# Seven block products from tile 4 on in place of tile 2, two tiles split earlier, and one load moved ahead of two stores

**Profile.** How to read it: one execution, slowest core, us unless ns; L and a number is a source line. 1 busy time by engine, 2 the same in 40 slices (tenths; PEclk the granted TensorE clock), 3 DMA queues, 4 the chain that set the end, 5 groups by cost and what they waited for, 6 DMA issues and landing times.

```text
span 949.3 us, 17324 instructions
## 1 busy us (share of the span) xinstructions
PE 876.4 (92%) x6758; PEld 730.7 (77%) x6758; DVE 405.9 (43%) x872; ACT 389.9 (41%) x821; POOL 427.7 (45%) x353
## 2 busy tenths in 40 slices
PE   2899999999968997988789998999999999989997
PEld 0446866677835454766589898999999999989997
DVE  2307315334758885533411486553333337511001
ACT  4124144431536775563342565544444446021120
POOL 0032130411478000624426488988888773334250
PEclk9999999999999999999899998999999999999999
DMA  8932533317438201873628302333333324043421
GB/s 319 357 154 90 197 114 122 105 55 157 141 134 223 83 1 34 252 237 108 165 67 273 106 26 66 106 94 90 89 91 103 101 85 124 9 135 93 126 73 36
DMA packets 129803, 117.31 MB, mean 124 GB/s; under 512 B 14243, under 2 KB 108132, under 8 KB 129492
## 3 DMA queue, kind: packets, MB, share of 16 engines
q1 hardware_dynamic: 125002, 100.65, 35.1%
q0 software_dynamic: 4720, 15.55, 5.0%
HBM read 110.88 MB, written 9.45 MB: 127 GB/s over the span
## 4 chain that ended last, share of the span: by engine, by line
PE 78%; DVE 7%; ACT 5%; DMA 5%; issue 2%; POOL 2%; SPq 1%; DVEq 0%; POOLq 0%
PE bank L1697 14%; PE bank L1698 14%; PE bank L1699 14%; PE bank L1050 6%; PE bank L1382 3%; PE bank L1161 3%; PE bank L1129 3%; PE bank L1143 3%; PE bank L1136 2%; DMA z<-in_w_ada_dram 2%; PE bank L1499 2%; PE bank L1095 1%; PE bank L1469 1%; POOL room_r L894 1%; PE bank L1177 1%
## 5 line engine op out<-in xcount | busy, mean ns | idle before, releaser
L1697 PE MATMUL bank<-qk_r,ring_r 128*128 128x272 f32 x388 | 111.9, 288 | 0.0
L1699 PE MATMUL bank<-qk_r,ring_r 128*128 128x272 f32 x388 | 111.6, 288 | 0.0
L1698 PE MATMUL bank<-z_r,ring_r 128*128 128x272 f32 x388 | 111.5, 287 | 0.0
L964 POOL DMA_DIRECT2D z<-in_cache_kv_dram x64 | 34.2, 536 | 119.3 <-PE bank L1050 80.3
L1699 PEld LDWEIGHTS bank<-qk_r,ring_r 128*128 128x128 f32 x388 | 73.0, 188 | 0.0
L1697 PEld LDWEIGHTS bank<-qk_r,ring_r 128*128 128x128 f32 x388 | 72.9, 188 | 0.0
L1698 PEld LDWEIGHTS bank<-z_r,ring_r 128*128 128x128 f32 x388 | 72.9, 188 | 0.0
L987 POOL TENSOR_TENSOR ring_r<-ring,ring_r 128x1024 fp32r<-128x1024 f32 x24 | 62.1, 2591 | 22.7 <-ACT ring_r L2182 22.7
L1050 PE MATMUL bank<-cs,room 128*128 128x128 f32 (+3 forms) x296 | 42.2, 285 | 19.6 <-DMA room<-in_nsa_norm_dram 11.8
L1050 PEld LDWEIGHTS bank<-cs,room 128*128 128x128 f32 (+3 forms) x296 | 34.0, 147 | 25.8 <-issue 15.0
L1698 PE MATMUL bank<-room_r,ring_r 128*128 128x272 f32 x176 | 51.4, 292 | 0.0
(11 more groups left out here) (531 smaller groups left out, 2547.6 us busy)
## 6 DMA issues: line engine op xcount, KB each, us to landing
ring<-in_w_ada_dram SPq DMA_DIRECT2D x8, 2048.0 KB, 8.3
ring<-in_w_in_dram SPq DMA_DIRECT2D x3, 2048.0 KB, 8.9
room<-in_cache_kv_dram SPq DMA_DIRECT2D x32, 192.0 KB, 3.3
ring<-in_w_up_dram SPq DMA_DIRECT2D x12, 512.0 KB, 3.8
ring<-in_w_gate_dram SPq DMA_DIRECT2D x12, 512.0 KB, 3.8
ring<-in_cache_kv_dram SPq DMA_DIRECT2D x27, 192.0 KB, 4.1
z<-in_w_ada_dram SPq DMA_DIRECT2D x2, 2048.0 KB, 20.2
z<-in_cache_kv_dram POOLq DMA_DIRECT2D x64, 64.0 KB, 4.1
```

The costliest lines, as they stand in the source:

```text
L964: pool.dma_start(vpage[s][:, n, :], cache[bass.ds(page, 1), :, 384:512].rearrange("a p c -> (a p) c")).then_inc(ld_v, 16)
L1697: pe.matmul(dst, rounded(high), rounded(in_high), start=first, stop=False, skip_group_check=True)
L1698: pe.matmul(dst, rounded(high), rounded(in_low), start=False, stop=False, skip_group_check=True)
L1699: return pe.matmul(dst, rounded(low), rounded(in_high), start=False, stop=last, skip_group_check=True)
```

**Timings so far.**

| | before |
|---|---|
| time, median of 3 runs | 960.11 us |
| the profiled execution's own time | 950.95 us |
| its span | 949.3 us |
| TensorE busy (matrix products) | 876.4 us, 92% |
| VectorE / ScalarE / GpSimd busy | 43% / 41% / 45% |
| first product of tile 1 | 555.6 us |
| load of a whole up or gate tile (512 KB), issue to landing, median | 3.8 us |
| load of a down part (512 KB), issue to landing, median | 5.3 us |
| rounding of a whole up or gate tile (ScalarE, line 2182), each | 1.05 us |
| its remainder (GpSimd, line 987), mean; undisturbed | 2.59 us; 2.4 us |

**Computes.**

```python
x = x + g1 * (mix @ p['w_out'])                       # output product
h2 = _rms(x, p['norm2']) * (1.0 + sc2) + sh2
u = h2 @ p['w_up']                                    # 1024 x 2816
u_ext = jnp.concatenate([conv_prev, u], axis=1)
conv = sum(u_ext[:, k:k + T] * p['conv_w'][k] for k in range(3)) + p['conv_b']
y = (jax.nn.gelu(conv) * (h2 @ p['w_gate'])) @ p['w_down']
x = x + g2 * y
```

**Change tried.** The first tile by block products is tile 4, and tile 2 becomes a plain one. The weights of tile 0 are loaded during the output product (after its fourth tile's load), rounded there between two of its roundings, and their remainders are taken between its remainders; tile 1's follow right after, ahead of the last square. The order on ScalarE and VectorE around tiles 0 and 1 is written out: the feature sums' roundings are split around tile 2's weights, and their remainders come after both gated tiles. The first feature sum waits for half of the features only. The load of the third down tile is issued ahead of the stores of the tails.

```diff
@@ -382,7 +382,7 @@
         HK = KD // 2
-        PAIRED = 2
+        PAIRED = 4
...
@@ -788,6 +798,9 @@
...
+                if n == 3:
+                    sp.wait_ge(da_pe, 10 * TURNS)
+                    load_unit(0)
...
@@ -855,14 +858,14 @@
             load_down(0)
             load_down(1)
+            load_down(2)
             sp.wait_ge(ut_ok, 6)
             sp.dma_start(out[8].rearrange("l b k f -> (l b k) f"), ustage[0:2, :]).then_inc(st_y, 16)
             sp.dma_start(out[9].rearrange("l b k f -> (l b k) f"), ustage[2:18, :]).then_inc(st_y, 16)
-            for n in range(KD + 1):
-                if n + 2 < KD:
-                    load_down(n + 2)
-                if n:
-                    store_result(n - 1)
+            for n in range(KD):
+                if n + 3 < KD:
+                    load_down(n + 3)
+                store_result(n)
             sp.wait_ge(st, 16 * 12)
             sp.wait_ge(st_y, 16 * (2 + 2 * KD))
@@ -970,6 +973,11 @@
...
+            def up_rest(n, j):
+                low, high = u_low[n % 2][j], u_high[n % 2][j]
+                pool.wait_ge(u_high_ok, high_count(n, j))
+                pool.tensor_tensor(rounded(low), low, high_part(high), ALU.subtract).then_inc(u_split, 1)
+
...
@@ -977,16 +985,12 @@
                     if n > 3:
                         pool.wait_ge(vm_ok, NB + n - 3)
                     square_sum(n - 2)
+                if n >= 6:
+                    up_rest(0, n - 6)
             pool.wait_ge(vm_ok, NB + KD - 3)
             square_sum(KD - 2)
-
-            def up_rest(n):
-                for j in range(2):
-                    low, high = u_low[n % 2][j], u_high[n % 2][j]
-                    pool.wait_ge(u_high_ok, high_count(n, j))
-                    pool.tensor_tensor(rounded(low), low, high_part(high), ALU.subtract).then_inc(u_split, 1)
-
-            up_rest(0)
+            for j in range(2):
+                up_rest(1, j)
@@ -1028,11 +1032,12 @@
                 pool.wait_ge(u_split, rest_count(n, "sum4"))
                 block_rest(n, S4)
-            for n in range(1, FT):
+            for n in range(2, FT):
                 if paired(n):
                     block_rests(n)
                 else:
-                    up_rest(n)
+                    for j in range(2):
+                        up_rest(n, j)
             for n in range(KD):
@@ -2173,13 +2178,15 @@
...
                 x_column(k)
+            def rounded_up(n, j):
+                a.wait_ge(ld_u[n % 2][j], loaded_up(n)[j])
+                a.activation(rounded(u_high[n % 2][j]), u_low[n % 2][j], ACT.Copy).then_inc(u_high_ok, 1)
+
             for n in range(2, KD):
                 rounded_out(n)
                 squared(n - 2)
-
-            def rounded_up(n, j):
-                a.wait_ge(ld_u[n % 2][j], loaded_up(n)[j])
-                a.activation(rounded(u_high[n % 2][j]), u_low[n % 2][j], ACT.Copy).then_inc(u_high_ok, 1)
+                if n >= 5 and n < 7:
+                    rounded_up(0, n - 5)
             def rounded_block(n, *which):
@@ -2196,10 +2203,10 @@
...
-            rounded_up(0, 0)
-            rounded_up(0, 1)
             squared(KD - 2)
             a.activation(dsm[:, 8:9], eps, ACT.Ln)
+            rounded_up(1, 0)
+            rounded_up(1, 1)
             squared(KD - 1)
             a.wait_ge(ss_out, 2)
@@ -2256,7 +2263,6 @@
...
-            rounded_up(1, 0)
...
@@ -2266,7 +2272,18 @@
...
-            for n in range(0, FT, 2):
+            up_scaled(0)
+            sums_high(S2, S3)
+            gelu(0)
+            for j in range(2):
+                rounded_up(2, j)
+            sums_high(S1, A22)
+            up_scaled(1)
+            rounded_act(0)
+            gelu(1)
+            rounded_up(3, 0)
+
+            for n in range(2, FT, 2):
                 following = n + 2 < FT
                 if paired(n):
@@ -2280,8 +2297,6 @@
...
-                if n == 0:
-                    sums_high(S2, S3, S1, A22)
                 if following:
                     if paired(n + 2):
...
@@ -2913,9 +2928,10 @@
...
-            v.wait_ge(fe_ok, XF + KD)
+            v.wait_ge(fe_ok, XF + HK)
             v.tensor_tensor(B11, B12, B11, ALU.subtract).then_inc(feat_ok, 1)
             v.wait_ge(feat_ok, XT + 1)
+            v.wait_ge(fe_ok, XF + KD)
             v.tensor_tensor(B12, B22, B12, ALU.subtract).then_inc(feat_ok, 1)
...
@@ -2936,14 +2952,7 @@
...
                     act_rest(n - 1)
-                if n == 0:
-                    v.wait_ge(feat_ok, XT + 4)
-                    for i, q in enumerate((S2, S3)):
-                        sum_low(i, q)
                 gated_up(n)
-                if n == 0:
-                    for i, q in enumerate((S1, A22)):
-                        sum_low(2 + i, q)
                 if n == FT - 2:
                     for k in range(ACT_EARLY, ACT_EARLY + 5):
@@ -2954,6 +2963,10 @@
...
                 gated_up(n + 1)
+                if n == 0:
+                    v.wait_ge(feat_ok, XT + 4)
+                    for i, q in enumerate((S2, S3, S1, A22)):
+                        sum_low(i, q)
             for k in range(ACT_EARLY + 8, FT):
                 act_rest(k)
             for b in range(6):
```

More of the change, by code:

```diff
@@ L778, in _, with load_unit @@
             sp.wait_ge(da_pe, 10 * (TURNS - 1) + 2)
+            w_ug = [A[n][0].rearrange("(k p) n -> p k n", p=P) for n in ("w_up", "w_gate")]
+            def load_unit(n):
+                for j in range(2):
+                    if n > 1:
+                        sp.wait_ge(u_out, out_count(n - 2, j))
+                    sp.dma_start(u_low[n % 2][j].rearrange("p (k n) -> p k n", k=KD),
+                                 w_ug[j][:, :, n * P:(n + 1) * P]).then_inc(ld_u[n % 2][j], 16)
             for n in range(KD):
@@ L795, in _ @@
                                  w_ada[:, part, m * 512:(m + 1) * 512]).then_inc(ld_frows, 16)
-            w_ug = [A[n][0].rearrange("(k p) n -> p k n", p=P) for n in ("w_up", "w_gate")]
-            def load_unit(n):
-                for j in range(2):
[L803 to L806, removed]
             def load_blocks(n):
@@ L816, in load_blocks @@
                                  w_ug[j][:, HK * deep:HK * (deep + 1), n * P:(n + 1) * P]).then_inc(done, 16)
-            load_unit(0)
             load_unit(1)
```

**Forecast.** The prediction took TensorE to be the bound where the change acts, at 0.122 us a product. Its terms, -7.0 + 1.5 + 1.0 - 4.2 = -8.7 us, gave 951.5 us, range 947 to 957.

**Effect.** New time over old: 0.9888, so faster.

After the change the kernel takes 949.08 us (945.67 to 951.50, 4 runs) beside 959.69 us (956.97 to 962.02, 4 runs) for the kernel before: a ratio of 0.9888, interval 0.9843 to 0.9932, so 10.6 us less, between 6.5 and 15.1 us. The time lies within the range of the prediction.

The account below looks back on a forecast made before the run.

Parts of the forecast that it names:

- The sum: All terms for tile 2 and the third down tile together: -7.0 + 1.5 + 1.0 - 4.2 = -8.7 us.
- 7.0 us lost at tile 2: From 568 to 580 us TensorE started 41 products, worth 5.0 us, in 12 us; the change wins this back.
- 1.5 us back for twelve more products: Tile 2 made whole is 96 products in place of 84, at 0.122 us each: 1.5 us more.
- 1.0 us allowed for a new wait: At tile 2, 1 us allowed for a wait for its weights, with its low clock.
- 4.2 us lost at the third down tile: A 2.57 us wait for GpSimd, then 38 products in 6.3 us in place of 4.6: 4.2 us to win.
- it can go 12 us earlier: The third down tile's load can go out when the first down product ends, more than covering its wait.
- the 1.7 us of low clock: Behind the third down tile's wait, 38 products took 6.3 us in place of 4.6, at clock 0.75.
- GpSimd then comes to tile 2's weights with nothing queued: Ahead of tile 2, GpSimd is free because tiles 0 and 1 are rounded into the output product; no separate size.
- The sums of the features move behind tile 0's GELU: Around tile 0, the feature sums go behind its GELU, where ScalarE and GpSimd have gaps; no separate size.
- ready about when tile 1 ends: Tile 2's weights, after one 1.05 us rounding and one 2.4 us remainder, are ready near 567.9 us.
- The opening of tile 0 doesn't move: Tile 0's start is fed at TensorE's own pace and should not move; no gain or loss counted.

**Why the prediction was right, and which of its reasons was not.**

The main cause of the gain is that TensorE, which sets the pace of the second half, no longer stops in two places: at the start of tile 2 of the up and gate products, and at the third tile of the down product. Before, only 41 products of 128x272 started in the 12 us from 568 to 580 us, and 38 in the 6.3 us from 838.7 us; after, 100 and 53 start in the stretches that answer to them, all at a granted clock of 1.00. At tile 2 two edits are enough for it, the move of the block products to tile 4 and the rounding of tile 2's weights right behind tile 0's GELU: with these two alone, made to the kernel before, there was no wait at tile 2. At the down tile it is the earlier load: with only that undone, TensorE waited 2.27 us again. From the first output product to the last product of GELU and gate the kernel went from 316.7 to 311.0 us, from there to the end from 143.6 to 139.4 us: 9.9 us together, against 10.6 us (6.5 to 15.1) by the times. The spans of the two profiles are equal (949.3 and 949.2 us) only because the code ahead of the output product, which was already 9.7 us late before anything edited ran, took 485.3 us in one execution and 495.0 us in the other; the median times less the two stretches leave 499.3 us before and 498.7 us after.

The sum was -8.7 us, 1.2 us short of the 9.9 us. Point by point:

- *7.0 us lost at tile 2, 1.5 us back for twelve more products, 1.0 us allowed for a new wait.* The stretch fell by 5.7 us, which is 7.0 - 1.5 = 5.5 us nearly. The allowed wait did not come: no wait at tile 2 is in the trace, nor one at tile 4. That is most of the 1.2 us.
- *4.2 us lost at the third down tile because its load was issued late; it can go 12 us earlier.* The right place, and it went 12.3 us earlier. The two traces give 4.2 us, but that they give just this is partly luck. With the changed kernel's load put back behind the stores and the rest of the change kept, TensorE waited 2.27 us and then ran on at 0.125 us a product; that stretch was 141.9 us, and the kernel took 953.62 us instead of 949.08 us. In the five kernels with the late load the stretch was 143.6, 143.0, 141.9, 142.1 and 141.8 us, which is 2.4 to 4.2 us over the 139.4 us. The two highest are the two in which the clock fell behind the wait, which cost 1.6 and 1.7 us on top of the wait's own length. The prediction took the 1.7 us of low clock from one trace as if it always came with the wait. The times, 4.5 us apart, don't tell 2.4 from 4.2 us.
- *GpSimd then comes to tile 2's weights with nothing queued, since tiles 0 and 1 are rounded and split during the output product.* This step failed as a cause. With the early split taken out of the changed kernel, the stretch up to the last product of GELU and gate was 311.06 us as against 311.0 us, and the time 949.71 us as against 949.08 us; GpSimd stood idle for 7.63 us ahead of tile 2's weights there too. What GpSimd had in hand before were tile 2's block steps, and the move to tile 4 takes them away. The split does speed up VectorE's sums of the features (the first two took 3.29 and 3.36 us without it, 1.28 and 1.29 us with it), which gives slack that nothing here uses.
- *The sums of the features move behind tile 0's GELU; tile 2's weights then need one rounding right behind the GELU and one remainder, ready about when tile 1 ends.* The first half doesn't describe the edit. The four sums stay ahead of the GELU. Their four roundings all stood behind it before; now two stand ahead of it and two behind tile 2's roundings, and VectorE takes its remainders of them after its products for tiles 0 and 1. The second half is what counts. Moving the block products to tile 4 alone gave nothing: 958.48 us, ratio 1.0005 (0.9973 to 1.0036), with a wait of 2.92 us at tile 2, because its weights were rounded only after four feature roundings. With the move and the new order on ScalarE (two feature roundings, GELU, tile 2's two roundings, then the other two) and nothing else, the wait was gone and the stretch was 311.06 us. In the changed kernel the first remainder of tile 2 was done 3.5 us before tile 1 ended.
- *The opening of tile 0 doesn't move.* Right: it starts 58.2 us after the first output product before, 58.1 us after.

The reason under it all is a date. Tile 1 begins 70.4 us after the first output product and is 12.0 us long, so by 82.4 us two things must be there: VectorE's product of GELU and gate for tile 0 (it frees the banks) and the first split weights of tile 2. In the kernel before, the product for tile 0 started at 84.7 us; with the move to tile 4 alone at 81.2 us, with the early split alone at 80.8 us, with the move and ScalarE's order at 79.4 us, in the changed kernel at 75.5 us, and it takes 0.7 us. So all four kernels meet the date with it; with the move alone it was tile 2's weights that missed it. With the early split alone and block products still in tile 2, the stretch was 311.4 us: a wait of 1.68 us stayed inside tile 2, about what its 12 fewer products save. So, by one trace of each, the early split and the move with its order are two remedies for one stop, and having both brings no more than either. By the times the move with its order is clear of noise (ratio 0.9950, 0.9910 to 0.9990), the early split alone is not (0.9968, 0.9925 to 1.0011). That the move itself would be needed beside the early split is not shown, nor what the order on ScalarE would do without the move. That may be something: in the kernel before, GpSimd stood idle for 4.21 us, until 571.92 us, for roundings of tile 2's blocks that ScalarE took only after the four feature roundings.

**What to carry to other kernels.**

Where one engine sets the pace and a change leaves it no less work, the change can win no more than that engine's stops: list its waits, add the products that are missing from the stretches behind them, and stop counting there. For each wait write down the date by which its inputs must be ready and when each comes; once all of them meet the date, making one earlier still buys only slack, so a change with several parts may hold several remedies for one stop. When the head of a program varies by more than the gain from one execution to the next, compare traces from an instruction that both kernels share, not by their spans, and look for a stretch of low clock that the change can't have caused before you read a difference (one trace here had 1.8 us of it).

**What the runs showed of the hardware that was not expected.**

- The same sum of 128x1088 f32 on VectorE takes 1.29 us while GpSimd is idle and 2.26 to 3.37 us while GpSimd runs an elementwise operation; GpSimd's remainders of 128x1024 take 9.48 us for two beside VectorE's work and 4.77 us without. The Trainium skill, page SBUF — State Buffer, section "Who interferes with whom", says that a VectorE instruction with two SBUF inputs contends with a GpSimd instruction that reads SBUF; these traces agree.
- A short stop of TensorE does not always cost clock. In the five kernels with the late load the stops at the third down tile were 2.57, 1.85, 2.27, 2.44 and 2.18 us; soon behind the first two the products came 0.23 us apart for 13 to 15 products (granted clock 0.51 and 0.52, the lower of the two levels, 1.2 GHz), behind the other three they came 0.125 us apart (granted clock 1.00). The length of the stop doesn't order them. The Trainium skill, page TensorE: Matmul & The Clock Gate, section "Part 1: The HAM clock gate", says that the number of slow products at a kernel's start varies between runs of one kernel. It says so of a start and not of such stops, and no run here shows what decides it.
